# An encoder layer on eight cores: column blocks of the input projection in another order, and odd Fourier rows in other buffers

## What was changed

The units come as v, the attention gates `ga`, the neighbour's u, two of the four Fourier gates, q, k, v of the halo, own u, and the other two Fourier gates; only v and the neighbour's u still go block by block. Where the ten activation blocks are loaded (`X_LOADS`) and squared (`X_SQUARES`) is now a table by item number instead of every eight items. At the start the first weight unit is issued once three quarters of block 0 have landed, and block 1 once that unit has landed. The tables `csm` and `wfb` get addresses behind those that lie over `hTb`, and the reload of own u's partner waits for the halo's last item. The buffers of the even heads are laid out together, the 16 odd rows of `ur` (`urO`) lie over them and are loaded while head 7 runs; `wo01` gets another address.

```diff
 UNITS = ([("v", i, ("own",)) for i in range(4)]
+         + [("ga", i, ("own",)) for i in range(4)]
          + [("u", i, ("oth",)) for i in range(4)]
-         + [("ga", i, ("own",)) for i in range(4)]
+         + [("gf", i, ("own",)) for i in range(2)]
+         + [("q", i, ("own",)) for i in range(4)]
          + [("k", i, ("halo", "own")) for i in range(4)]
          + [("v", i, ("halo",)) for i in range(4)]
-         + [("q", i, ("own",)) for i in range(4)]
-         + [("gf", i, ("own",)) for i in range(2)]
          + [("u", i, ("own",)) for i in range(4)]
          + [("gf", i, ("own",)) for i in range(2, 4)])
...
+X_FROM = {1: 0, 2: 8, 3: 16, 4: 34, 5: 46, 6: 66, 7: 74, 8: 96, 9: 104}
+X_SQUARES = {X_FROM[b] + i: 8 * b + 2 * i for b in X_FROM for i in range(4)}
+X_ROOT = {X_FROM[b] + 4: b for b in X_FROM}
+
+X_LOADS = {0: [(1, 2), (1, 3), (2, 0), (2, 1)], 8: [(2, 2), (2, 3), (3, 0), (3, 1)],
+           16: [(3, 2), (3, 3), (4, 0), (4, 1)], 24: [(4, 2), (4, 3), (5, 0), (5, 1)], 40: [(5, 2), (5, 3)],
+           42: [(6, 0), (6, 1)], 54: [(6, 2), (6, 3)], 56: [(7, 0), (7, 1)], 76: [(7, 2), (7, 3)],
+           78: [(8, 0), (8, 1)], 84: [(8, 2), (8, 3)], 86: [(9, 0), (9, 1)], 103: [(9, 2), (9, 3)]}
...
-    for first in (0, 4):
-        items += [Item(u, sub, UNITS[u][2][0], b) for b in range(4) for u in range(first, first + 4) for sub in range(2)]
-    for u in range(8, len(UNITS)):
-        items += [Item(u, sub, where, b) for sub in range(2) for where in UNITS[u][2]
-                  for b in range(N_TOKEN_BLOCKS[where])]
+    for u, (kind, i, wheres) in enumerate(UNITS):
+        if u < 4 or wheres == ("oth",):
+            if i == 0:
+                items += [Item(u + j, sub, wheres[0], b) for b in range(4) for j in range(4) for sub in range(2)]
+        else:
+            items += [Item(u, sub, where, b) for sub in range(2) for where in wheres
+                      for b in range(N_TOKEN_BLOCKS[where])]
...
-                qT = SBn(s2, "qT", 2, [128, NT], BF16)
-                kT = SBn(s2, "kT", 2, [128, 4096], BF16)
-                vT = SBn(s2, "vT", 2, [128, 4096], BF16)
+                qT, kT, vT, Vd = [], [], [], []
+                for i in range(2):
+                    qT.append(SB(s2, "qT%d" % i, [128, NT], BF16))
+                    kT.append(SB(s2, "kT%d" % i, [128, 4096], BF16))
+                    vT.append(SB(s2, "vT%d" % i, [128, 4096], BF16))
+                    Vd.append(SB(s2, "Vd%d" % i, [128, 69, 128], BF16))
...
-                wo01 = SB(sCD, "wo01", [128, 16, 1024], BF16)
                 with ExitStack() as s2:
-                    ur = SB(s2, "ur", [128, 32, 1024], BF16)
+                    urO = SB(s2, "urO", [128, 16, 1024], BF16)
+                    urE = SB(s2, "urE", [128, 16, 1024], BF16)
+                    po = PSn(s2, "po", 8, [128, 512], F32)
+                with ExitStack() as s2:
+                    SB(s2, "over_urO", [128, 16, 1024], BF16)
+                    SB(s2, "over_urE", [128, 16, 1024], BF16)
                     TB = [TB0, SB(s2, "TB1", [128, 16, 512], BF16)]
-                    po = PSn(s2, "po", 8, [128, 512], F32)
+                    wo01 = SB(s2, "wo01", [128, 16, 1024], BF16)
...
             h.dma_start(out=g16[:], in_=rms_g).then_inc(d_c, 16)
+            h.wait_ge(d_w[0], 16)
             sp_load_x(h, 1, 0)
             sp_load_x(h, 1, 1)
             sp_proj(h)
...
                     if it.own and it.kind == "u" and it.b == 0:
                         if it.head == 0:
+                            h.wait_ge(s_acc, FIRST_U_OWN)
                             sp_load_uo(h, 0)
...
                 if hd == 7:
                     sp_load_TB(h, 0)
+                    h.wait_ge(s_pv, 7 * N_BLOCKS)
+                    sp_load_ur(h, 0)
+                    sp_load_ur(h, 1)
                     h.dma_start(out=mixT[:, 8:16, :], in_=GFS.rearrange("c p k -> p c k")).then_inc(d_mf, 16)
...
             h.wait_ge(s_mixA, 8)
             h.wait_ge(s_pv, 8 * N_BLOCKS)
-            sp_load_ur(h, 0)
-            sp_load_ur(h, 1)
             sp_load_TB(h, 1)
             sp_load_ur(h, 2)
             sp_load_ur(h, 3)
...
         def pool_program(h):
+            h.wait_ge(d_xq[2], 16)
             pool_load_unit(h, 0)
-
             h.wait_ge(d_xq[3], 16)
...
-                if n == 4:
+                if n == 12:
                     pool_load_unit(h, loaded)
                     loaded += 1
```

More of the change, by code:

```diff
@@ L98 @@
 N_QK = sum(it.qk for it in ITEMS)
-N_STREAM = 8 * (N_XB - 1)
 FIRST_QK = min(it.n for it in ITEMS if it.qk)
-FIRST_GF = min(it.n for it in ITEMS if it.kind == "gf")
+AFTER_QK = max(it.n for it in ITEMS if it.qk) + 5
 FIRST_U_OWN = min(it.n for it in ITEMS if it.kind == "u" and it.own)
@@ L258, in build @@
                 with ExitStack() as s3:
-                    csm = SB(s3, "csm", [128, 4, 2, 256], BF16)
-                    wfb = SB(s3, "wfb", [128, 4, 2, 256], BF16)
                     us = SB(s3, "us", [128, NT + 4], F32)
@@ L266, in build @@
                     fg = SBn(s3, "fg", 2, [128, 4096], BF16)
+                    csm = SB(s3, "csm", [128, 4, 2, 256], BF16)
+                    wfb = SB(s3, "wfb", [128, 4, 2, 256], BF16)
                     fx = SBn(s3, "fx", 2, [128, 2, 128], BF16)
@@ L284, in build @@
                 q16 = SB(s2, "q16", [128, NT], BF16)
-                Vd = SBn(s2, "Vd", 2, [128, 69, 128], BF16)
                 PT = SBn(s2, "PT", NP, [128, 512], BF16)
@@ L436, in sp_proj @@
             for n in range(len(ITEMS) + 2):
[L437 to L444, removed]
+                for block, quarter in X_LOADS.get(n, []):
+                    sp_load_x(h, block, quarter)
                 if n == FIRST_QK:
@@ L449, in sp_proj @@
                     h.dma_start(out=sinT[:], in_=rope_d[1]).then_inc(d_rope, 16)
-                if n == FIRST_GF + 4:
+                if n == AFTER_QK:
                     h.wait_ge(s_rot, N_QK)
@@ L488, in sp_load_ur @@
             at = (16 + 8 * q) % 32
-            h.dma_start(out=ur[:, at:at + 8, :], in_=US[at:at + 8].rearrange("t p c -> p t c")).then_inc(d_ur[q], 16)
+            to = (urO if q < 2 else urE)[:, at % 16:at % 16 + 8, :]
+            h.dma_start(out=to, in_=US[at:at + 8].rearrange("t p c -> p t c")).then_inc(d_ur[q], 16)
         def sp_program(h):
@@ L608, in pool_program @@
             for n in range(len(ITEMS) + 2):
-                if n < N_STREAM and n % 8 < 4:
-                    pool_x_sum(h, 8 * (n // 8 + 1) + 2 * (n % 8))
-                    pool_x_sum(h, 8 * (n // 8 + 1) + 2 * (n % 8) + 1)
-                if n == 4:
+                if n in X_SQUARES:
+                    pool_x_sum(h, X_SQUARES[n])
+                    pool_x_sum(h, X_SQUARES[n] + 1)
+                if n == 12:
                     pool_load_unit(h, loaded)
@@ L617, in pool_program @@
                     loaded += 1
-                if n == FIRST_GF + 4:
+                if n == AFTER_QK:
                     h.wait_ge(s_rot, N_QK)
                     h.dma_start(out=wfb[:], in_=w_f.rearrange("g (c p) e -> p g c e", p=128)).then_inc(d_wf, 16)
+                if n == FIRST_U_OWN:
+                    h.wait_ge(s_acc, FIRST_U_OWN)
                     h.memset(us[:, NT:NT + 1], 0.0)
@@ L746, in pe_proj @@
                     pe_item(h, it)
-                    if n < N_STREAM and n % 8 == 4:
-                        pe_x_sum(h, n // 8 + 1)
+                    if n in X_ROOT:
+                        pe_x_sum(h, X_ROOT[n])
                     g = group_after(it)
@@ L857, in pe_program @@
                 h.wait_ge(d_TB[i % 2], 16 * (i // 2 + 1))
+                rows = urO if tile == 16 else urE
                 for e in range(8):
@@ L866, in pe_program @@
                             h.wait_ge(d_ur[i], 16)
-                        m = h.matmul(po[n % 8][:], lhsT=ur[:, tile + k, 128 * e:128 * e + 128], rhs=TB[i % 2][:, k, :],
+                        m = h.matmul(po[n % 8][:], lhsT=rows[:, (tile + k) % 16, 128 * e:128 * e + 128], rhs=TB[i % 2][:, k, :],
                                      start=k == 0, stop=k == k_tiles - 1)
@@ L926, in act_proj @@
                     a = n % NA
-                    if n < N_STREAM and n % 8 < 4:
-                        act_x_square(h, 8 * (n // 8 + 1) + 2 * (n % 8))
-                        act_x_square(h, 8 * (n // 8 + 1) + 2 * (n % 8) + 1)
+                    if n in X_SQUARES:
+                        act_x_square(h, X_SQUARES[n])
+                        act_x_square(h, X_SQUARES[n] + 1)
                     if n == FIRST_QK:
@@ L947, in act_proj @@
                             h.activation(out=ot[it.ot][:], in_=pacc[a][:], func=AF.Silu).then_inc(s_evA, 1)
-                    if n < N_STREAM and n % 8 == 4:
-                        act_x_root(h, n // 8 + 1)
+                    if n in X_ROOT:
+                        act_x_root(h, X_ROOT[n])
                     g = group_after(it)
@@ L1081, in dve_proj @@
```

(5 more changed lines are left out.)

## The program it belongs to

```python
def _layer(x, rms_gain, w_in, q_norm_gain, k_norm_gain, w_fourier, w_out):
    h = _rmsnorm(x, rms_gain)
    proj = jnp.einsum('bsd,de->bse', h, w_in)
    q, k, v, g_a, u_f, g_f = jnp.split(proj, [A, 2 * A, 3 * A, 4 * A, 4 * A + F], axis=-1)
    q = _partial_rope(_rmsnorm(q.reshape(B, S, N_HEADS, HEAD_DIM), q_norm_gain))
    k = _partial_rope(_rmsnorm(k.reshape(B, S, N_HEADS, HEAD_DIM), k_norm_gain))
    v = v.reshape(B, S, N_HEADS, HEAD_DIM)
    attn = _dilated_attention(q, k, v).reshape(B, S, A)     # three dilated windows of 128 keys, merged
    attn = attn * jax.nn.silu(g_a)
    four = _fourier_mix(u_f, w_fourier) * jax.nn.silu(g_f)  # 2-D DFT over positions and channels
    mix = jnp.concatenate([attn, four], axis=-1)
    return x + jnp.einsum('bse,ed->bsd', mix, w_out)
```

## The kernel as it stood

| what | before |
|---|---|
| median of 3 runs | 1697.88 us (1692.73 to 1904.3) |
| the profiled execution's time | 1697.71 us |
| its span, slowest core (core 1) | 1696.2 us |
| spans of the eight cores | 1666.8 to 1696.2 us |
| granted TensorE clock, core 1 | 0.970 |
| busy: TensorE matmuls / VectorE / ScalarE / GpSimd | 90% / 40% / 33% / 26% of the span |

### Profiler output for the unedited kernel

The page is one execution under the profiler, slowest core; times in us unless marked ns, Lnnn a source line. Parts: engine busy times, 40 slices in busy tenths (PEclk is TensorE's granted clock), DMA queues, the critical chain, the costliest instruction groups (busy, mean ns, idle before and its releaser), DMA issues.

```text
span 1696.2 us, 25293 instructions; the slowest of 8 cores (1666.8 to 1696.2 us)
## 1 busy us (share of the span) xinstructions
PE 1520.8 (90%) x8108; PEld 751.3 (44%) x8108; DVE 685.4 (40%) x856; ACT 555.3 (33%) x869; POOL 437.3 (26%) x321
## 2 busy tenths in 40 slices
PE   0899699699999999999999999698898469989999
PEld 0344244244444444444445454366566324434444
DVE  1766366420133330233019781078778513312111
ACT  2343344321344441344322223287777400000000
POOL 2233223200266660466204230123333200100000
PEclk9999899989999999999999999799999779999999
DMA  9667846824322227422624222422326095597564
GB/s 230 171 198 189 200 140 212 188 59 87 78 72 69 69 65 159 91 63 60 118 69 112 76 66 78 169 76 78 135 88 224 25 274 110 81 188 173 154 156 143
DMA packets 113820, 211.87 MB, mean 125 GB/s; under 512 B 10336, under 2 KB 77024, under 8 KB 101856
## 3 DMA queue, kind: packets, MB, share of 16 engines
q1 hardware_dynamic: 91536, 167.79, 31.5%
q0 software_dynamic: 22160, 42.47, 16.7%
HBM read 193.97 MB, written 58.72 MB: 149 GB/s over the span
## 4 chain that ended last, share of the span: by engine, by line
PE 70%; DMA 10%; DVE 9%; ACT 4%; issue 3%; POOL 2%; SPq 0%; DVEq 0%; ACTq 0%; POOLq 0%
PE ps_pacc L699 44%; PE ps_py L883 11%; PE ps_po L867 5%; DMA sb_xr<-x_own 3%; DMA VS<-sb_ot 2%; DVE sb_accN L1139 2%; DVE sb_sqb L1011 2%; DMA UOS<-sb_ot 2%; ACT sb_sqb L899 2%; DVE sb_accD L1141 2%; POOL sb_xacc L574 2%; PE ps_pvt L781 1%; PE ps_pnum L832 1%; DMA sb_ur<-US 1%; DMA sb_xq<-x_t 1%
## 5 line engine op out<-in xcount | busy, mean ns | idle before, releaser
L699 PE MATMUL ps_pacc<-sb_hTa,sb_wbf 128*128 128x512 bf16 x3072 | 685.5, 382 | 12.5 <-DVE sb_hTa L1022 6.8
L699 PEld LDWEIGHTS ps_pacc<-sb_hTa,sb_wbf 128*128 128x128 bf16 x3072 | 301.7, 98 | 385.8 <-issue 32.0
L699 PE MATMUL ps_pacc<-sb_hTb,sb_wbf 128*128 128x512 bf16 x1024 | 230.0, 385 | 3.6 <-ACT sb_ot L945 3.6
L883 PE MATMUL ps_py<-sb_wo,sb_mixT 128*128 128x512 bf16 x1024 | 224.6, 382 | 8.8 <-DVE sb_yo L1178 7.1
L883 PEld LDWEIGHTS ps_py<-sb_wo,sb_mixT 128*128 128x128 bf16 x1024 | 100.7, 99 | 132.7 <-issue 14.5
L699 PEld LDWEIGHTS ps_pacc<-sb_hTb,sb_wbf 128*128 128x128 bf16 x1024 | 101.2, 99 | 130.7 <-issue 14.2
L574 POOL TENSOR_TENSOR sb_xacc<-sb_xacc,sb_sqb 128x512 f32<-128x512 f32 x70 | 88.6, 1265 | 199.9 <-DVE sb_sqb L1011 199.8
L983 ACT ACTIVATE sb_PT<-ps_psc 128x512 bf16<-128x512 f32 x192 | 113.6, 602 | 57.3 <-PE ps_psc L803 56.9
L587 POOL TENSOR_TENSOR sb_ot<-sb_t 32x512 bf16<-32x512 f32 x80 | 100.5, 1256 | 116.8 <-DVE sb_t L1105 114.6
L1094 DVE SCALAR_TENSOR_TENSOR sb_ot<-ps_pacc,sb_kg_t,sb_rs 128x512 bf16<-128x512 f32 x48 | 36.0, 751 | 211.5 <-ACT sb_rs L961 211.5
L1178 DVE TENSOR_TENSOR sb_yo<-ps_py,sb_xr 128x512 f32<-128x512 f32 x64 | 44.2, 691 | 188.7 <-PE ps_py L883 100.7
(11 more groups left out here) (85 smaller groups left out, 1513.5 us busy)
## 6 DMA issues: line engine op xcount, KB each, us to landing
sb_xq<-x_t SPq DMA_DIRECT2D x40, 1024.0 KB, 10.5
sb_wbf<-w_in POOLq DMA_DIRECT2D x32, 1024.0 KB, 10.5
sb_xr<-x_own SPq DMA_DIRECT2D x64, 256.0 KB, 4.5
y<-sb_yo SPq DMA_DIRECT2D x64, 256.0 KB, 4.0
VS<-sb_ot SPq DMA_DIRECT2D x64, 128.0 KB, 5.0
KS<-sb_ot SPq DMA_DIRECT2D x64, 128.0 KB, 1.9
US<-sb_ug SPq DMA_DIRECT2D x64, 128.0 KB, 1.9
sb_vT<-VS SPq DMA_DIRECT2D x8, 1024.0 KB, 4.9
```

The source lines that it names most:

```text
L699: m = h.matmul(pacc[a][:], lhsT=wbf[sl][:, c, 128 * it.sub:128 * it.sub + 128], rhs=src[:, c, :], start=c == 0, stop=c == 15)
L883: m = h.matmul(py[n % 4][:], lhsT=mixT[:, c, 128 * t:128 * t + 128], rhs=wt[:, c, l0:l0 + 512], start=c == 0, stop=c == 15)
```

## Forecast, written ahead of the run

TensorE was taken to bound the kernel almost everywhere, its idle time being what can be won. Terms of 28 + 18 + 3 + 2 = 51 us gave 1647 us, between 1625 and 1670.

## On the chip

Faster: a run takes 2.9% less time than it did.

| what | before | after |
|---|---|---|
| median of 4 runs | 1697.54 us | 1647.26 us (1645.13 to 1740.18) |
| ratio to before, 95% interval | | 0.9713 (0.9684 to 0.9742) |
| the profiled execution's time | 1697.71 us | 1645.13 us |
| its span, slowest core | 1696.2 us (core 1) | 1643.6 us (core 4) |
| spans of the eight cores | 1666.8 to 1696.2 us | 1629.0 to 1643.6 us |

A forecast was written before the change was run, and what follows sets the result against it.

The forecast's parts named there:

- Odd rows behind attention: After attention TensorE waits 33.5 us for the odd Fourier rows; loading them during the last head gains 33 - 5 = 28 us.
- The 5 us: Some 5 us of waiting may return: odd and gate rows before the last gate load, and less time for the second table.
- New order of the units: While activations stream in: of 25.9 us of sum waits and 9.1 us behind ScalarE's evictions, about 18 us won.
- 2 us of clock: Over the kernel: 2 us gained from clock regained after shorter waits.
- two jams: During activation loading: stores take 33 to 35 us to land, ScalarE squares late, TensorE waits; given back in part and mostly.
- The second old jam: The later stretch of late stores while activations stream in; forecast to be mostly given back, within the 18 us.
- the first jam: Loads of 4 MB activations from item 24 and 4 MB weights at items 25 to 31 unchanged; given back in part.
- The start: First wait for sums of squares, 39.5 us: 3 us won, as the first block no longer shares the engines with weights.
- The way to a slower time: Both jams whole, table switches lengthen squares, last head's extra 4 MB delays later loads: about 1715 us; chance of slower 0.04.

## Afterwards

### Why the total was forecast right, though the sizes of its terms were not

The forecast was 1647 us, between 1625 and 1670, and 1647.26 us was measured (ratio 0.9713, 0.9684 to 0.9742). The main cause of the gain is the early load of the odd Fourier rows: added to the kernel before by itself it saved 32.6 us (ratio 0.9808), and taken out of the changed kernel it cost 33.4 us. That the total agrees to within a microsecond is luck: two terms were forecast too small and one too large, and the errors cancel.

- **Odd rows behind attention: 28 us forecast, 33 measured.** The forecast took the whole wait for these rows off the path, and 5 us back for later loads that they might delay. The mechanism was right: 33.5 us of waiting for these rows became a wait of 3.6 us for attention's last sums. The 5 us did not come back. The last head's gates, whose load was issued at 1307 us behind the rows, landed after 17.5 us; the multiplication that needs them began at 1331.50 us and had waited for VectorE, not for them. It began 10.3 us after attention's last recorded matmul, at 1321.22 us; before it was 10.0 us. The second table of DFT factors, issued at 1335.71 us, landed after 9.5 us, some 8 us before the second slice of the position DFT began.
- **New order of the units: 18 us and 2 us of clock forecast, some 6 to 9 measured.** This is the term that was most mis-sized. The order alone took 1689.2 us (ratio 0.9966, 0.9955 to 0.9977), 5.8 us less than the kernel before; beside the early rows it gave 8.7 us. The forecast said that of two jams, stretches in which TensorE waits because stores land late, the first would be given back in part and the second mostly. Too much of the first stayed: TensorE waited 9.40 us and 1.06 us there, where it had waited 13.2 us in all before (the slowest core of each profile); over all cores it was 7.1 to 10.5 us, where it had been 10.5 to 14.8. A 128 KB store still took 33.70 us to land behind 4 MB of activations and four weight units, and ScalarE stood 21.65 us until a store freed a buffer for its next eviction. The squares moved by two items (an item is 128 columns times 512 tokens), but it was the stores that were late. With those activations issued eight items later, behind the weights, this jam was gone and the kernel 11 us faster. The second old jam (15.3 us at 313 to 343 us in the trace before) is gone, but the new table made a wait in its place, which the forecast did not look for: the second half of block 7 is issued at item 76 for a sum at item 78, and TensorE waits 9.02 us for it. Issued at item 72 it cost 1.68 us. And in the kernel with the order alone, which waits 11 us less in this part, some 6 us came back as longer waits for attention's first load and in the Fourier groups.
- **What filled the first jam.** The forecast counted 4 MB of activations and 4 MB of weights, by the sizes in the profile's table, 1 MB for a weight unit as for a quarter of activations. A unit is read as f32 and lands as bf16. In the jam, from 140 to 180 us, 4.19 MB of weights took 63.1% of the DMA engines' 40 us and 4.70 MB of activations and stores 37.6%: 6.0 us of all 16 engines for a MB of weights (40 x 0.631 / 4.19) and 3.2 us for a MB of the others. The DMA engines were busy throughout at 223 GB/s.
- **The start: 3 us forecast, 7.5 measured.** Block 0's last quarter landed at 18.52 us instead of 24.96 once weights and block 1 stood behind it, and the first projection matmul came at 39.57 us instead of 46.01. With the old start put back the kernel took 1657.6 us; by the intervals the 7.5 us are known to some 6 us either way, and the 6.4 us of the traces lie within them. The forecast named the cause, that the first block no longer shares the engines with weights, and took too little for it: what had shared them was a weight unit and half of block 1.
- **The way to a slower time.** The forecast named three things: both jams whole, squares lengthened by ScalarE's table switches, and the last head's loads holding up its gates. None of them came in full. The first jam stayed for the most part and the second in another form; ScalarE loaded tables 15 times instead of 9, at 1.28 us each, but a square took 1.05 us as before; and the gates were not held up.

The Trainium skill, "DMA: Bandwidth & Descriptors", under "Issuing engines are not separate DMA queues", says that transfers begun by the scalar, sync or gpsimd engine run on the same 16 DMA engines and interleave. By that rule, weights from GpSimd's queue slow SyncE's stores though the queues are two; the trace agrees, with the store of 33.70 us and the 63.1% of the engines' time that the weights took.

### What to carry to other kernels

Look for a wait at a seam between two stages, for data that were ready long before; here it was the largest gain, 33 of 49 us. Find which buffers of the stage before come free early, and lay the next stage's first operand over them. When an order of work is changed to spread loads, go through it item by item: what stands in each queue in front of a small store, and for each load how long from the moment that its buffer is free to its first use; a table that is to mend two jams can make a third, as this one did at block 7. Weigh a load by the share of the DMA engines that it takes in the trace, not by the bytes that land.

### What the runs showed of the hardware that was not expected

The casting loads (f32 in HBM, bf16 in SBUF) took almost twice the DMA engines' time of the plain ones for each MB that landed: 6.0 against 3.2 us of all 16 engines in this stretch, and over the whole span 6.5 against 3.2 (42.47 MB in 16.8% and 167.79 MB in 33.0% of 1643.6 us). All casting loads come from GpSimd's queue (q0) and all large plain ones from SyncE's (q1), so that the cast and not the queue is the cause was not shown. The DMA view of the changed kernel, 140 to 180 us (queue: packets, MB, share of the 16 engines; then issues with their size and median us to landing):

```profile
DMA packets 1702, 8.92 MB, mean 223 GB/s; under 512 B 180, under 2 KB 678, under 8 KB 678
...
q0 software_dynamic: 573, 4.19, 63.1%
q1 hardware_dynamic: 1127, 4.70, 37.6%
...
sb_wbf<-w_in POOLq DMA_DIRECT2D x4, 1024.0 KB, 17.0
...
VS<-sb_ot SPq DMA_DIRECT2D x6, 128.0 KB, 32.1
```

The cores do not end together, and the two of a pair (0 and 1, 2 and 3, 4 and 5, 6 and 7) differ: in all eight profiles they ended 4 to 20 us apart, and it was not always the same one that was late. Half of the spans of the kernel with the order alone:

```profile
core 0: 1667.6 us, clock 0.979
core 1: 1684.8 us, clock 0.972
core 2: 1669.7 us, clock 0.978
core 3: 1687.5 us, clock 0.973
...
```

17 to 18 us lie between the two of a pair here, and 4 to 12 us in the changed kernel. The time is that of the slowest core, so the jams count on the later core of a pair. The Trainium skill, "HBM Reference", under "Specifications (TRN2)", says that the two cores of a pair share the bandwidth of one HBM domain. The pairs agree with that; no run here let one core of a pair work alone, so that this is the cause was not shown.
